# MLP weights in pairs of 16 KB rows, the closing norm's fold one step earlier, parameters on ScalarE's queue

### Which function is being tuned?

```python
def rmsnorm(x, g):
    return x * rsqrt(mean(x * x) + EPS) * g

def squared_relu_mlp(h, w_up, w_down):        # 2048 -> 8192 -> 2048
    return square(relu(h @ w_up)) @ w_down

def sublayer(x, c_act, w_ada, b_ada, g_pre, g_post, fn):
    shift, scale, gate = split(c_act @ w_ada + b_ada, 3)
    h = rmsnorm(x, g_pre) * (1 + scale) + shift
    return x + gate * rmsnorm(fn(h), g_post)

# one layer, all f32:
x = sublayer(x, silu(c), ada_w[0], ada_b[0], norm_pre[0], norm_post[0], latent_attention)
x = sublayer(x, silu(c), ada_w[1], ada_b[1], norm_pre[1], norm_post[1], squared_relu_mlp)
```

### What does the change do?

Two neighbouring `up` or `dn` units come as one transfer into two neighbouring slots: 128 rows of 16 KB. Partition p then holds the rows 2(p mod 64) and 2(p mod 64)+1 of unit i (p under 64) or i+1 (p from 64 on), so the inner index is woven. What meets it is woven as well: `x2n` is written in the new order, the hidden chunk is turned by strided slices, the sums of shift and scale of the second norm are taken with strided slices, and the columns of its parameters are moved once by small products with a selection matrix (`pick`). The last two `dn` units, the `ada` units and all of attention stay single. The fold goes ahead of the third late unit (before: between the third and the fourth), and the parameters are issued on ScalarE's queue, not SyncE's.

```diff
+MLP = AT["up", 0]
+PAIR_AT = [u for u in range(MLP, len(ORDER) - 1, 2)
+           if ORDER[u][0] in ("up", "dn") and ORDER[u + 1] == (ORDER[u][0], ORDER[u][1] + 1) and ORDER[u] != ("dn", 4 * CHUNKS - 2)]
+FIRST = {v: u for u in PAIR_AT for v in (u, u + 1)}
...
+    def woven(v, k, h):
+
+        return v.rearrange("p (i k q h) -> p i k q h", i=2, k=4, h=2)[:, :, k, :, h]
...
     def _(sp):
-        sp.dma_start(pcol[:], params).then_inc(par_full, 16)
...
         for u, x in enumerate(ORDER):
             if u >= RAW:
                 read(sp, ORDER[u - RAW])
-            if u >= AT["up", 0]:
+            if u >= MLP and FIRST.get(u, u) == u:
                 filled(sp, ORDER[u - FLYING])
...
+            if u in PAIR_AT:
+                continue
+            (kind, i), slot = x, slot_of(u)
+            if kind in ("up", "dn"):
+                both = units[kind][i - i % 2:i - i % 2 + 2].rearrange("i (q h) n -> (i q) (h n)", h=2)
+                src = both[:, i % 2 * UNIT:i % 2 * UNIT + UNIT]
...
+            elif u in FIRST:
+                sp.dma_start(raw[:, slot - 1:slot + 1, :].rearrange("p s n -> p (s n)"), both).then_inc(raw_full[slot - 1], 16)
...
     def _(act):
         A = nc.scalar.activation
 
+        act.dma_start(pcol[:], params).then_inc(par_full, 16)
...
         for n in range(4):
-            V.tensor_scalar(x2n[:, blocks[n]], res[:, blocks[n]], stat[0:OWN, 50:51], None, ALU.mult).then_inc(xn2_done, 1)
+            V.tensor_scalar(x2n.rearrange("t (a h k i q) -> t a i k q h", a=2, h=2, k=4, i=2)[:, n // 2, n % 2],
+                            res[:, blocks[n]].rearrange("t (k q h) -> t k q h", k=4, h=2), stat[0:OWN, 50:51], None,
+                            ALU.mult).then_inc(xn2_done, 1)
...
+        for first, n in MOVED:
+            to, src = (v.rearrange("p (m i k) -> p m i k", i=2, k=4) for v in (ps[:, 2, first:first + n], pcol[:, first:first + n]))
+            for h in (0, 1):
+                for i in (0, 1):
+                    op_ = M(to[OWN * i:OWN * i + OWN, :, h, :], pick[:, h, :], src[:, :, i, :], start=True, stop=True)
+        op_.then_inc(pick_ps, 1)
...
+            wave = up_rows[:, c % 2, :].rearrange("p (a q h) -> p a q h", a=2, h=2)
             for k in range(4):
-                op_ = M(ps[:, c % 2, k * OWN:(k + 1) * OWN], up_rows[:, c % 2, k * P:(k + 1) * P], two_eye[:], start=True, stop=True)
+                op_ = M(ps[:, c % 2, k * OWN:(k + 1) * OWN], wave[:, k // 2, :, k % 2], two_eye[:], start=True, stop=True)
...
-        for g in range(LATE - 1):
+        for g in range(LATE - 2):
             late_gate(g)
         pe.wait_ge(relu_done, CHUNKS)
         for h in (0, 1):
             pe.wait_ge(y_sq, 5 + h)
             op_ = M(ps[:, 0, 0:1], fold[:], stat[:, 32 + h:33 + h], start=h == 0, stop=h == 1)
         op_.then_inc(sq_fold, 1)
+        late_gate(LATE - 2)
         late_gate(LATE - 1)
```

More of the change, by code:

```diff
@@ L142, with slot_of @@
 NUMBER = {x: n for n, x in enumerate(x for x in ORDER if x[0] not in ("ada", "rope"))}
+MLP = AT["up", 0]
+PAIR_AT = [u for u in range(MLP, len(ORDER) - 1, 2)
+           if ORDER[u][0] in ("up", "dn") and ORDER[u + 1] == (ORDER[u][0], ORDER[u][1] + 1) and ORDER[u] != ("dn", 4 * CHUNKS - 2)]
+FIRST = {v: u for u in PAIR_AT for v in (u, u + 1)}
+def slot_of(u):
+    return (u + MLP % 2) % RAW
+FULL = {}
+for u in range(len(ORDER)):
+    first = FIRST.get(u, u)
+    FULL[u] = (slot_of(first), sum(1 for v in range(first + 1) if slot_of(v) == slot_of(first) and FIRST.get(v, v) == v))
 SPLITS = [x for x in ORDER if is_split(x)]
@@ L191, in trunk @@
     w_rope = work_p[:, 0:UNIT].rearrange("p (k m) -> p k m", k=KT)
+    pick = latent[:, 0:2 * OWN].rearrange("p (h q) -> p h q", h=2)
     p_t = work_p[:].rearrange("p (k m) -> p k m", k=TT)
@@ L250, in tiled @@
         return v.rearrange("p (k n) -> p k n", k=n)
+    def woven(v, k, h):
+        return v.rearrange("p (i k q h) -> p i k q h", i=2, k=4, h=2)[:, :, k, :, h]
+    MOVED = ((C_PRE + KT, KT), (C_BIAS + SHIFT2, 2 * KT))
     par_full, kv_full, pos_full, mask_full, own_full = (sem(n) for n in ("par_full", "kv_full", "pos_full", "mask_full", "own_full"))
@@ L255, in trunk @@
     raw_full = [sem(f"raw_full{s}") for s in range(RAW)]
+    pick_ps, pick_out = sem("pick_ps"), sem("pick_out")
     half_full = [sem(f"half_full{k}") for k in (0, 1)]
@@ L281, in filled @@
     def filled(eng, x):
-        u = AT[x]
-        eng.wait_ge(raw_full[u % RAW], 16 * (u // RAW + 1))
-        return raw[:, u % RAW, :]
+        slot, count = FULL[AT[x]]
+        eng.wait_ge(raw_full[slot], 16 * count)
+        return raw[:, slot_of(AT[x]), :]
     def used(eng, x):
@@ L327, in _ @@
                 read(sp, ORDER[u - RAW])
-            if u >= AT["up", 0]:
+            if u >= MLP and FIRST.get(u, u) == u:
                 filled(sp, ORDER[u - FLYING])
-            src = units[x[0]][x[1]]
-            if x != HALVED:
-                sp.dma_start(raw[:, u % RAW, 0:src.shape[1]], src).then_inc(raw_full[u % RAW], 16)
-            else:
+            if u in PAIR_AT:
[4 more added lines that the diff above has]
+                src = both[:, i % 2 * UNIT:i % 2 * UNIT + UNIT]
+            else:
+                src = units[kind][i]
+            if x == HALVED:
                 for k in (0, 1):
                     half = slice(1024 * k, 1024 * k + 1024)
-                    sp.dma_start(raw[:, u % RAW, half], src[:, half]).then_inc(half_full[k], 16)
+                    sp.dma_start(raw[:, slot, half], src[:, half]).then_inc(half_full[k], 16)
+            elif u in FIRST:
+                sp.dma_start(raw[:, slot - 1:slot + 1, :].rearrange("p s n -> p (s n)"), both).then_inc(raw_full[slot - 1], 16)
+            else:
+                sp.dma_start(raw[:, slot, 0:src.shape[1]], src).then_inc(raw_full[slot], 16)
         for n in (0, 2):
@@ L345, in _ @@
         G = nc.gpsimd
+        G.memset(pick, 0.0).then_inc(consts, 1)
+        pool.wait_ge(consts, 1)
+        G.affine_select(out=pick, in_=pick, compare_op=ALU.not_equal, fill=1.0, base=0,
+                        pattern=[[-1, 2], [-2, OWN]], channel_multiplier=1).then_inc(consts, 1)
         G.memset(ident[:], 0.0).then_inc(consts, 1)
@@ L351, in _ @@
         G.memset(mask_v.bitcast(F32), 0.0).then_inc(consts, 1)
-        pool.wait_ge(consts, 6)
+        pool.wait_ge(consts, 8)
         G.affine_select(out=ident[:], in_=ident[:], compare_op=ALU.not_equal, fill=1.0, base=0,
@@ L358, in _ @@
                         pattern=[[-1, P]], channel_multiplier=1).then_inc(consts, 1)
-        pool.wait_ge(consts, 9)
+        pool.wait_ge(consts, 11)
         G.affine_select(out=two_eye[:], in_=two_eye[:], compare_op=ALU.not_equal, fill=1.0, base=-OWN,
@@ L363, in _ @@
                         pattern=[[-1, P]], channel_multiplier=1).then_inc(consts, 1)
-        pool.wait_ge(consts, 11)
+        pool.wait_ge(consts, 13)
         G.affine_select(out=fold[:], in_=fold[:], compare_op=ALU.not_equal, fill=1.0, base=OWN,
@@ L398, in _ @@
         act.wait_ge(mask_full, 16)
-        act.wait_ge(consts, 13)
+        act.wait_ge(consts, 15)
         A(mask_v[0:1, :], mask_row, ACT.Copy).then_inc(mask_done, 1)
@@ L699, in _ @@
         reduced()
+        dve.wait_ge(pick_ps, 1)
+        for first, n in MOVED:
+            V.tensor_copy(pcol[:, first:first + n], ps[:, 2, first:first + n]).then_inc(pick_out, 1)
         ada(2)
@@ L746, in _ @@
         dve.wait_ge(rot_read, 2)
-        dve.wait_ge(consts, 13)
+        dve.wait_ge(pick_out, len(MOVED))
+        dve.wait_ge(consts, 15)
         for r in range(4):
@@ L919, in col_sum @@
             for i in range(8):
-                op_ = M(ps[:, sum_bank(a), i:i + 1], acc[:, a % 2, i * P:(i + 1) * P], ones[:, 0:1],
-                        start=a > 0, stop=a > 0 or i == 7)
+                if 8 * a in range(SHIFT2, GATE2):
+                    for r in (0, 1):
+                        op_ = M(ps[OWN * r:OWN * r + OWN, sum_bank(a), i:i + 1], woven(acc[:, a % 2, :], i % 4, i // 4)[:, r, :],
+                                ones[:, 0:1], start=True, stop=True)
+                else:
+                    op_ = M(ps[:, sum_bank(a), i:i + 1], acc[:, a % 2, i * P:(i + 1) * P], ones[:, 0:1],
+                            start=a > 0, stop=a > 0 or i == 7)
             op_.then_inc(col_ps, 1)
@@ L942, in _ @@
             M(ps[:, 7, :], ones[:], sq_ring[:, k % 2, :], start=k == 0, stop=k == KT - 1).then_inc(sq_ps, 1)
+        pe.wait_ge(par_full, 16)
+        pe.wait_ge(consts, 2)
+        for first, n in MOVED:
+            to, src = (v.rearrange("p (m i k) -> p m i k", i=2, k=4) for v in (ps[:, 2, first:first + n], pcol[:, first:first + n]))
[3 more added lines that the diff above has]
+        op_.then_inc(pick_ps, 1)
         pe.wait_ge(c_done, 1)
@@ L949, in _ @@
         pe.wait_ge(kv_out, 1)
+        pe.wait_ge(pick_out, len(MOVED))
         for j in range(4):
@@ L970, in _ @@
         pe.wait_ge(cq_out, 1)
-        pe.wait_ge(consts, 13)
```

(3 more changed lines are left out.)

### What does the profiler show before the change?

The page is one execution under the profiler, slowest core; times in us unless marked ns, Lnnn a source line. Parts: engine busy times, 40 slices in busy tenths (PEclk is TensorE's granted clock), DMA queues, the critical chain, the costliest instruction groups (busy, mean ns, idle before and its releaser), DMA issues.

```text
span 841.1 us, 6950 instructions; the slowest of 8 cores (835.9 to 841.1 us)
## 1 busy us (share of the span) xinstructions
PE 675.8 (80%) x2536; PEld 410.3 (49%) x2536; DVE 560.7 (67%) x469; ACT 316.1 (38%) x327; POOL 5.0 (1%) x18
## 2 busy tenths in 40 slices
PE   7777986988898999697687777658788687887876
PEld 2633332368766784133454554435455554454453
DVE  3767767666577683417869776776666766676675
ACT  4240011031311220003265545345655665566563
POOL 1000000000000000000000000000000000000000
PEclk9768889898998999999598898898999999999999
DMA  8999999999999999999999999999999999999996
GB/s 269 341 348 343 324 340 343 346 325 341 341 346 333 343 342 345 342 335 327 339 338 342 337 335 343 341 340 338 342 337 336 339 339 321 345 340 339 339 341 223
DMA packets 39175, 281.04 MB, mean 334 GB/s; under 512 B 4387, under 2 KB 4515, under 8 KB 5158
## 3 DMA queue, kind: packets, MB, share of 16 engines
q1 hardware_dynamic: 38896, 279.82, 98.3%
q10 hardware_dynamic: 246, 0.79, 0.3%
HBM read 280.07 MB, written 0.52 MB: 334 GB/s over the span
## 4 chain that ended last, share of the span: by engine, by line
DMA 78%; PE 13%; DVE 5%; SPq 3%; issue 1%; ACT 1%; DVEq 0%
DMA raw<-w_up 24%; DMA raw<-w_dn 23%; DMA raw<-w_ada 23%; DMA raw<-w_ckv 4%; DMA raw<-w_uk 4%; DVE acc L653 4%; PE ps L1044 2%; SPq L332 2%; PE ps L1021 2%; PE ps L962 2%; PE ps L1057 2%; PE ps L1080 1%; PE ps L958 1%; PE ps L1022 1%; PE ps L1006 0%
## 5 line engine op out<-in xcount | busy, mean ns | idle before, releaser
L832 DVE TENSOR_TENSOR split<-raw,split 128x2048 fp32r<-128x2048 f32 x111 | 253.6, 2291 | 115.1 <-ACT split L518 115.0
L518 ACT ACTIVATE split<-raw 128x2048 fp32r<-128x2048 f32 x111 | 211.6, 1911 | 160.8 <-DMA raw<-w_up 95.9
L653 DVE SCALAR_TENSOR_TENSOR acc<-raw,csil,acc 128x1024 f32<-128x1024 f32 x169 | 217.0, 1284 | 65.8 <-DMA raw<-w_ada 59.5
L1133 PE MATMUL ps<-split,h_parts 128*128 128x512 f32 x192 | 90.0, 469 | 61.6 <-DVE split L832 58.6
L1133 PE MATMUL ps<-split,small 128*128 128x512 f32 x256 | 105.0, 410 | 39.0 <-DVE split L832 38.6
L1134 PE MATMUL ps<-split,small 128*128 128x512 f32 x256 | 100.2, 391 | 0.0
L1133 PEld LDWEIGHTS ps<-split,h_parts 128*128 128x128 f32 x192 | 42.1, 219 | 93.6 <-issue 47.6
L1134 PE MATMUL ps<-split,h_parts 128*128 128x512 f32 x192 | 84.7, 441 | 0.0
L1133 PEld LDWEIGHTS ps<-split,small 128*128 128x128 f32 x256 | 48.0, 188 | 66.0 <-issue 57.5
L962 PE MATMUL ps<-raw,feat 128*128 128x512 f32 x128 | 66.1, 664 | 0.0
L1151 PE MATMUL ps<-raw,feat 128*64 128x512 f32 x128 | 58.8, 602 | 0.0
(11 more groups left out here) (172 smaller groups left out, 542.9 us busy)
## 6 DMA issues: line engine op xcount, KB each, us to landing
raw<-w_ada SPq DMA_DIRECT2D x95, 1024.0 KB, 29.9
raw<-w_up SPq DMA_DIRECT2D x64, 1024.0 KB, 9.3
raw<-w_dn SPq DMA_DIRECT2D x64, 1024.0 KB, 9.1
raw<-w_wo SPq DMA_DIRECT2D x16, 1024.0 KB, 28.5
raw<-w_uq SPq DMA_DIRECT2D x6, 1024.0 KB, 29.4
feat<-xt SPq DMA_DIRECT2D x4, 1024.0 KB, 11.6
raw<-w_cq SPq DMA_DIRECT2D x4, 1024.0 KB, 33.5
raw<-w_ckv SPq DMA_DIRECT2D x4, 1024.0 KB, 33.5
```

The costliest lines, as they stand in the source:

```text
L518: A(parts_of(x)[0], src, ACT.Copy).then_inc(hi_done, 1)
L653: op_ = V.scalar_tensor_tensor(out=to, in0=src[:, k], scalar=csil[:, 0, row:row + 1], in1=to, op0=ALU.mult, op1=ALU.add)
L832: V.tensor_tensor(low, src, high.bitcast(F32), ALU.subtract).then_inc(lo_done, 1)
L1133: M(o, st, low[:, cols], start=first, stop=False)
```

### How long did it take before?

| | before |
|---|---|
| median time of 3 runs (lowest to highest) | 848.3 us (847.89 to 848.7) |
| the profiled execution's own time | 842.86 us |
| its span, slowest core (core 1) | 841.1 us |
| spans of the 8 cores | 835.9 to 841.1 us |
| busy: TensorE, VectorE, ScalarE | 80%, 67%, 38% |
| HBM read, mean rate | 280.07 MB, 334 GB/s |
| share of the chain that ended last: DMA, TensorE, VectorE | 78%, 13%, 5% |
| issue to landing, `w_ada` / `w_up` / `w_dn`, median | 29.9 / 9.3 / 9.1 us |
| issue to landing of the two halves of the last unit | 8.2 us |

### What was expected?

The prediction took the kernel to be bound by its weight stream: 848.3 - 0.5 (fold) - 0.4 (parameters' issue) - 1.2 (longer rows) = 846.2 us, range 840.5 to 849.0.

### Faster or slower?

Slower: a run takes 1.2% more time than it did.

The changed kernel takes 855.78 us (median of 4, 855.30 to 862.37); the kernel before took 848.47 us beside it (median of 4, 847.89 to 848.70). The ratio is 1.0115, 95% interval 1.0085 to 1.0145: slower by 7.3 us, where a gain of about 2 us had been forecast. The profiled execution of the changed kernel took 862.37 us and is its longest, while that of the kernel before (842.86 us) is shorter than all its timed runs. So the two profiles show where time is lost, and overstate how much: they lie 19.5 us apart, the medians 7.3.

What follows compares the result with a forecast made beforehand.

Steps and rivals of the forecast that it cites:

- The rate is thus the same for a deep and a shallow queue: Weight stream, attention against MLP: about 340 GB/s with 30 us or three units queued, so only row length is new.
- A small effect of the longer row, 1.2 us of gain: MLP's 63 pairs, 390 us of stream: halving the rows gains 1.2 us, the mean of "nothing" and "a little".
- The fold, 0.5 us, called certain: Kernel's end: the norm's fold (0.54 us), moved to where TensorE waits for the third late unit, gives back 0.5 us.
- The reading that the last DMA was in by 833.5 us before: Kernel's end, before the change: last DMA in by about 833.5 us, last products ended at 836.3 us.
- The parameters' issue, 0.4 us: Kernel's start: the parameters' issue holds the stream back by 0.40 us; on ScalarE's queue that is gone.
- The rival that was named: MLP: pairs land together, splits start up to 3 us later, 1% less rate from uneven engine load; 851.4 us; slower: 0.13.

### Why was the prediction wrong?

**The main cause.** The pairs were put behind a gate that still counts three units: an issue in the MLP waits until the third unit before it has landed. Two units in one 2 MB transfer land only together, so at some issues less is left in SyncE's queue than before, and DMA engines run dry in a kernel whose time is its weight stream. Shown: without pairs, everything else of the change kept, the ratio to the kernel before is 1.0004 (0.9983 to 1.0025) against 1.0115 (1.0085 to 1.0145) with them; with the pairs kept and the gate set five units back instead of three it is 0.9985 (0.9957 to 1.0012). The same deeper gate in the kernel before gave 1.0025, so depth alone isn't a gain.

Two things make up the loss. The first is a hole: of two single `ada` units behind a pair, the second waited for the whole pair, with one unit left in the queue. Its issue came 6 us after the first and not 3.6; the stretch in which such units stand took 173.4 us and not 166.2 (mean of the cores), at a DMA share of 0.96 to 0.99 on the eight cores at 400 to 500 us, where it had been 0.99 to 1.00. With that one gate mended alone, the ratio was 1.0050 (1.0022 to 1.0079): over half of the loss by the middle values, if ratios of two chips may be compared. The second is the 16 KB row where only two units, one transfer, are queued at an issue. With the pairs' gate unchanged but rows of 8 KB the ratio was 1.0047 (1.0030 to 1.0063), where 16 KB rows on the same chip had 1.0127 (1.0090 to 1.0164; there the parameters were also issued on SyncE's queue, which the change's own 1.0115 shows to make no measurable difference). So either repair alone takes away more than half of the loss. The shares don't add, both repairs were not made together, and how much belongs to which stays open.

The records of the single packets say how the rate falls. Over all 8 cores, packets of 8 KB and more, idle being what their durations leave of 16 engines' time. The slower chip is one on which the kernel before takes 858.84 us, and "parameters on SyncE" is the change but for its parameters, which are issued where they were before:

```
                              420 to 560 us                  580 to 800 us
                           idle   per 8 KB   GB/s         idle   per 8 KB   GB/s
before                     0.4%    384 ns     340         0.4%    386 ns     339
the change                 1.5%    392 ns     329         1.0%    389 ns     333
gate mended at the hole    1.0%    390 ns     333         0.5%    387 ns     337
no pairs                   0.3%    393 ns     332         0.4%    392 ns     333    (slower chip)
pairs of 8 KB rows         1.3%    397 ns     326         0.4%    389 ns     335    (slower chip)
parameters on SyncE        1.3%    397 ns     326         0.4%    391 ns     334    (slower chip)
pairs, gate at five        0.5%    389 ns     335         0.3%    388 ns     337    (slower chip)
```

At 420 to 560 us, with the hole, idle engines and longer packets come together: 392 against 384 ns on one chip, 397 against 393 on the other. With pairs alone (580 to 800 us) the rate falls mainly in the profile of the change, its longest execution (333 GB/s against 339), and less once the hole is mended (337); on the slower chip the same pairs behind the same gate move 334 GB/s, the single units 333. Why packets lengthen where engines idle wasn't isolated.

So the mean rate there doesn't tell what the 16 KB rows cost; the differences between the cores tell part of it. Medians over the timed executions, us:

```
                                    mean of the 8 cores   slowest core
before, faster chip                        842.5              845.6
gate mended at the hole                    844.2              849.8
before, slower chip                        853.6              857.0
no pairs                                   852.9              857.7
pairs of 8 KB rows                         857.2              861.0
parameters on SyncE (16 KB rows)           859.6              867.1
pairs, gate at five                        851.4              854.8
```

With the hole mended the mean core loses 1.7 us and the slowest 4.2. Within a core there is a like sign. A transfer's semaphore is raised sixteen times, and the transfer has landed with the last. From the first to the last it takes, in the mean at 600 to 780 us, 2.7 us for single units, 2.4 us for pairs of 8 KB rows (each half counted by itself), and 3.1 to 3.6 us, at most 6.3, for pairs of 16 KB rows, all behind the gate of three. The two queued units behind which the next pair waits last 6.2 us at 340 GB/s (an estimate: 2.1 MB at that rate). So a part of the engines can come close to the end of their work while the last of them is still at the pair before. That this is what the 16 KB rows cost is argued, not shown; with the gate at five the same distance is 8.3 us and costs nothing.

**Step by step.**

*"The rate is thus the same for a deep and a shallow queue, and only the length of a row is new."* This was read from attention (30 us in the queue) and the MLP (9 us) at 340 and 339 GB/s, and holds for single units: the kernel before at a gate of five moved 339 GB/s as well. The step that failed is that it was carried over to pairs: "only the length of a row is new" was false. The landing unit was new too, and the gate's condition names units. The diff showed it: `filled` of any half waits for the whole pair. The same step put nothing for the gate into the sum, where the pairs behind it cost 7.3 us in all.

*A small effect of the longer row, 1.2 us of gain.* With 16 KB rows and enough queued the kernel as a whole is at 0.9985 of before, which is 1.3 us less, from 3.6 less to 1.0 more: the term may be right, and nothing as well. An undisturbed packet of 8 KB takes 309 ns and one of 16 KB 611 ns, 1.1% less per byte; on the slower chip the means are 392 ns for 8 KB without pairs and 388 ns for each half of 16 KB with the gate at five, so the few ns of the longer row are small beside the 80 ns that 8 KB take above their floor. Behind the gate of three the sign was the other one. The Trainium skill, "DMA: Bandwidth & Descriptors", section "Where 436 GB/s comes from", puts the limit of a core that shares its memory stack at about 358 GB/s. The trace agrees: with the engines busy all the time it shows 340 GB/s, and 332 to 337 on the slower chip.

*The fold, 0.5 us, called certain.* The closing norm's fold was to fill a wait of TensorE for the third late unit. Its size was right (0.54 us) and its place was not: that wait was there only because the splits were on time. With the last pair landed whole at 819.1 us, splits and products ran from there to the late products, the fold began at 835.45 us, after the third late unit had landed (835.03), and the late products behind it followed at once. From the issue of the last unit to the end the cores took 16.0 us in the mean, not 15.2. Nothing was gained. The reading that the last DMA was in by 833.5 us before was early, too: the second half of the last unit landed at 834.28 us, which would not have changed the gain.

*The parameters' issue, 0.4 us.* The stream did start at 2.78 us instead of 3.31, but beside and behind x the small transfers landed late, and the first square came at 12.18 us and not 7.47. The first `up` unit was issued at 383.0 us and not 381.8 (mean of the cores). With the parameters put back the ratio was 1.0127: neither the gain nor the lateness reaches the end.

*The rival that was named.* Splits up to 3 us later and 1% less rate because longer rows load the 16 engines less evenly, 851.4 us. The direction and the place, the MLP's rate, were right, and 851.4 us was too low by 4.4. Its mechanism has more for it than its chance of 0.13 said: 8 KB rows alone took the ratio from 1.0127 to 1.0047, and the engines' ends do lie further apart with 16 KB rows. But it had no hole in it, and with the gate at five long rows cost nothing.

### What carries over to other kernels?

When transfers are merged, every wait that counts them changes its meaning: work out again, for each issue, how many bytes are still queued at the moment when its gate opens, above all where merged and single transfers meet. A queue that is just deep enough for single transfers says nothing on merged ones, so set the depth anew before judging the row length. And a saving of half a microsecond in the last steps is real only if the wait that it fills is still there after the rest of the change.

### What did the runs show of the hardware?

- 16 KB rows bring little or nothing in a stream that is at 333 GB/s on each of 8 cores: 611 ns against 2 x 309 for an undisturbed packet, and in the mean 2 x 388 against 2 x 392 ns on the same chip (the former with the gate at five, the latter single units with the gate at three). In time that is 0.9985 and 1.0004 of the kernel before, with intervals that overlap.
- A drop of 1.1 points in the engines' busy time came with 2.1% longer packets, 3% of rate together (340 to 329 GB/s at 420 to 560 us, mean of the cores); on the slower chip 1 point came with 1% (332 to 326 GB/s).
- The engines of one core don't end a transfer together: from the first to the last of sixteen semaphore updates it took 2.7 us for 1 MB units with two more queued at the issue, and 8.1 us with four.
- Small transfers issued at the very start, beside 4 MB of x, land late once x goes first: positions issued at 1.20 us behind the first part of x were used at 7.34 us, where they had been used at 2.22 when issued at 0.75; parameters issued at 0.75 us both times, but with x beside them and not behind, were used at 7.41 us instead of 3.51.
